# A hybrid decoder block on eight cores: six split weight tiles, scores on row halves, queries ahead of the scores

**Trace summary.** The page is one execution under the profiler, slowest core; times in us unless marked ns, Lnnn a source line. Parts: engine busy times, 40 slices in busy tenths (PEclk is TensorE's granted clock), DMA queues, the critical chain, the costliest instruction groups (busy, mean ns, idle before and its releaser), DMA issues. The chain is left out here.

```text
span 650.8 us, 8679 instructions; the slowest of 8 cores (642.3 to 650.8 us)
## 1 busy us (share of the span) xinstructions
PE 597.9 (92%) x3310; PEld 507.6 (78%) x3310; DVE 519.8 (80%) x806; ACT 377.1 (58%) x480; POOL 44.6 (7%) x61
## 2 busy tenths in 40 slices
PE   2999899999999999999999988789788999999995
PEld 1998888889788898898988966577567977887664
DVE  2734997896968968788689689699799868988886
ACT  5645772544444544446445555667587567866675
POOL 2223500100101001001010000000000000000000
PEclk9999999999999999999999989989999989999999
DMA  8810622614316124152251368899999935999991
GB/s 277 281 66 33 197 66 69 183 41 125 104 33 196 57 79 158 32 156 73 65 166 64 106 213 257 268 338 292 308 328 295 309 132 168 312 346 326 325 337 60
DMA packets 33530, 117.80 MB, mean 181 GB/s; under 512 B 4624, under 2 KB 4784, under 8 KB 33488
## 3 DMA queue, kind: packets, MB, share of 16 engines
q1 hardware_dynamic: 31104, 112.74, 54.2%
q0 software_dynamic: 2096, 3.83, 2.1%
q10 hardware_dynamic: 288, 0.68, 0.4%
HBM read 116.55 MB, written 0.52 MB: 180 GB/s over the span
## 5 line engine op out<-in xcount | busy, mean ns | idle before, releaser
L315 PE MATMUL ps<-h_t,w_hi 128*128 128x512 f32 (+1 forms) x608 | 176.9, 376 | 0.0
L293 DVE TENSOR_TENSOR w_lo<-w_raw,w_hi 128x1024 fp32r<-128x1024 f32 x132 | 159.6, 1220 | 17.0 <-ACT w_hi L288 16.0
L288 ACT ACTIVATE w_hi<-w_raw 128x1024 fp32r<-128x1024 f32 x138 | 143.3, 1054 | 34.6 <-DMA w_raw<-wt 20.9
L315 PEld LDWEIGHTS ps<-h_t,w_hi 128*128 128x128 f32 x608 | 110.1, 191 | 21.0
L315 PE MATMUL ps<-h_t,w_lo 128*128 128x512 f32 (+1 forms) x304 | 113.5, 373 | 0.0
L332 PE MATMUL ps<-h_t,w_hi 128*128 128x256 f32 (+2 forms) x384 | 94.3, 319 | 1.4 <-DVE w_lo L293 0.9
L315 PEld LDWEIGHTS ps<-h_t,w_lo 128*128 128x128 f32 x304 | 58.0, 191 | 11.0
L329 PE MATMUL ps<-h_t,w_lo 128*128 128x128 f32 (+2 forms) x384 | 65.0, 251 | 0.0
L332 PEld LDWEIGHTS ps<-h_t,w_hi 128*128 128x128 f32 x384 | 59.7, 191 | 2.6 <-DVE w_lo L293 1.1
L329 PEld LDWEIGHTS ps<-h_t,w_lo 128*128 128x128 f32 x384 | 61.0, 188 | 0.0
L293 DVE TENSOR_TENSOR w_lo<-raw_more,w_hi 128x1024 fp32r<-128x1024 f32 x42 | 50.4, 1221 | 9.8 <-ACT w_hi L288 9.6
(11 more groups left out here) (223 smaller groups left out, 1041.1 us busy)
## 6 DMA issues: line engine op xcount, KB each, us to landing
w_raw<-wt SPq DMA_DIRECT2D x151, 512.0 KB, 5.3
raw_more<-wt SPq DMA_DIRECT2D x52, 512.0 KB, 11.1
xin<-x SPq DMA_DIRECT2D x8, 512.0 KB, 13.8
row<-rows POOLq DMA_DIRECT2D x5, 512.0 KB, 9.7
mem_in<-mem SPq DMA_DIRECT2D x2, 512.0 KB, 12.3
u_acc<-rows POOLq DMA_DIRECT2D x2, 512.0 KB, 10.1
row<-rows ACTq DMA_DIRECT2D x1, 512.0 KB, 7.3
res<-x SPq DMA_DIRECT2D x1, 512.0 KB, 15.3
```

The source lines that it names most:

```text
L288: act.activation(weights(n)[HI], raw(n), ACT.Copy).then_inc(w_hi_done, 1)
L293: eng.tensor_tensor(lo, raw(n), hi.bitcast(F32), ALU.subtract).then_inc(w_lo_p if by_pool(n) else w_lo_v, 1)
L315: last = pe.matmul(o, w[a][:, kd * P:(kd + 1) * P], moving(i, kd, b), start=(kd == 0 and a == b), stop=(kd == KD - 1 and a == LO))
```

**Old kernel.**

- measured times: 655.34 us median (648.91, 655.43, 655.34)
- the profiled execution: 652.54 us; span of its slowest core 650.8 us
- TensorE matmul (PE): 597.9 us busy, 92% of the span
- VectorE (DVE): 519.8 us, 80%
- ScalarE (ACT): 377.1 us, 58%
- GpSimd (POOL): 44.6 us, 7%
- DMA: 117.80 MB, mean 181 GB/s
- chain that ended last, by engine: DMA 7%, DVE 5%, PE 1%, ACT 1%

**Computes.**

```python
def forgetting_attention(q, k, v, log_f):            # 16 heads of 64, blocks of 128 queries
    c = jnp.cumsum(log_f, axis=1).transpose(0, 2, 1)
    ...
        s = jnp.einsum("bqhd,bkhd->bhqk", q[:, q0:k_end], k[:, :k_end]).astype(jnp.float32) * scale
        decay = c[:, :, q0:k_end, None] - c[:, :, None, :k_end]
        s = jnp.where(causal, s + decay, -jnp.inf)
        p = jax.nn.softmax(s, axis=-1)
        outs.append(jnp.einsum("bhqk,bkhd->bqhd", p.astype(v.dtype), v[:, :k_end]))

def hybrid_mixer(h, ...):
    z = jnp.einsum("btd,de->bte", h, w_in)
    (a_b, a_c, a_u, q, k, v, f_logit, c_val, c_gate, g_a, g_b, g_c) = split_columns(z)
    y_a = (a_b * causal_depthwise_conv(a_c * a_u, conv_a)) @ w_out_a
    y_b = forgetting_attention(q, k, v, log_sigmoid(f_logit + b_forget)) @ w_out_b
    u = causal_depthwise_conv(c_val * jax.nn.sigmoid(c_gate), conv_c) + conv_c_bias
    y_c = jax.nn.silu(layer_norm(u, ln_c_gain, ln_c_bias)) @ w_out_c
    return (ga * y_a + gb * y_b + gc * y_c) @ w_o    # ga, gb, gc: sigmoid gates

x = x + hybrid_mixer(rms_norm(x), ...)
x = x + memory_cross_attention(rms_norm(x), ...)     # 4 heads of 128, 256 memory rows
x = x + swiglu_ffn(rms_norm(x), ...)                 # 2816 wide
return rms_norm(x, final_norm)
```

**Patch.** The ring of split tiles gets six slots for the whole run. A pair's scores take q and k of both heads as they lie (head 0 on partitions 0 to 63, head 1 on 64 to 127), in three passes of 64 rows, and a fourth product of 64 rows (kb, qb) adds the padding and forget-gate rows; the two heads alternate. The next pair's queries are computed ahead of the scores, and their sum stands in VectorE's order ahead of the row maxima. The sums of branch a on VectorE move ahead of the sigmoid of branch c's gate. The forget-gate rows are stored once in HBM (c_rows), in place of SBUF, and are loaded from there pair by pair. Several buffers share space in a new way.

```diff
@@ -90,11 +88,11 @@
 
 R_MIX, R_GATE_B, R_GATE_C, R_GATE_A, R_MEM, R_X, R_FF, R_OUT = range(8)
 
-RAW, SPLIT = 5, 4
+RAW, SPLIT = 5, 6
 AHEAD = SPLIT - 1
 
-RAW_MORE, SPLIT_MORE = RAW + 4, SPLIT + 1
-T_RAW, T_SPLIT = (T_OB // RAW + 1) * RAW, (T_OB // SPLIT + 1) * SPLIT
+RAW_MORE = RAW + 4
+T_RAW = (T_OB // RAW + 1) * RAW
 
 B_MEM = TB
 B_X1, B_X2, B_OUT = B_MEM + MB, B_MEM + MB + 1, B_MEM + MB + 2
...
@@ -123,7 +119,7 @@
     return n - few if n < start + few else max(n - more, start - 1)
 
 
-RAW_RING, SPLIT_RING = (RAW, RAW_MORE, T_RAW), (SPLIT, SPLIT_MORE, T_SPLIT)
+RAW_RING, SPLIT_RING = (RAW, RAW_MORE, T_RAW), (SPLIT, SPLIT, 0)
 
 
 def raw_slot(n):
...
@@ -191,33 +181,40 @@
...
-            split_more = sb("split_more", [P, 2, T], R32, scope=s2)
...
-        kh = [sb(f"kh{h}", [P, 2, T], R32) for h in range(2)]
+        kb = sb("kb", [P, T], R32)
         vh = sb("vh", [P, 2, TB, P], R32)
-        v_t = sb("v_t", [P, T])
         pt = sb("pt", [P, 2, TB, 2 * P], R32)
-        qh = [sb(f"qh{h}", [P, 2, P], R32) for h in range(2)]
+        qq = sb("qq", [P, 2, P], R32)
+        qb = sb("qb", [P, P], R32)
         prob = sb("prob", [P, 2, T])
+        c_st = pt[0:NH, 0, :, :].rearrange("p j t -> p (j t)").rearrange("p (s t) -> p s t", s=2)
+        c_rows = nc.dram_tensor("c_rows", (NH, 2, T), F32, kind="Internal").ap()
...
@@ -473,36 +471,40 @@
                 pool.dma_start(dst, rows[r:r + 1, :].to_broadcast([P, D])).then_inc(done, 16)
 
             pool.wait_ge(n_ready, TB)
-            load_row(R_GATE_B)
-
-
-            bias = slice(DH, QK_ROWS)
+
             pool.wait_ge(w_lo_p, POOL_TILES[T_F + 1])
+            pool.memset(kb[:, :].bitcast(F32), 0.0).then_inc(bias_rows, 1)
+            pool.memset(qb[:, :].bitcast(F32), 0.0).then_inc(q_rows, 1)
+            pool.wait_ge(bias_rows, 1)
+            pool.wait_ge(q_rows, 1)
             for h in range(2):
-                if h:
-                    pool.wait_ge(q_rows, 1)
-                pool.memset(kh[h][bias, ROWS, :].bitcast(F32), 1.0).then_inc(bias_rows, 1)
-                pool.wait_ge(bias_rows, h + 1)
-                pool.memset(qh[h][bias, ROWS, :].bitcast(F32), -1.0).then_inc(q_rows, 1)
-
-            pool.wait_ge(bias_rows, 2)
-            pool.wait_ge(q_rows, 2)
+                bias = slice(h * DH, h * DH + ROWS)
+                pool.memset(kb[bias, :].bitcast(F32), 1.0).then_inc(bias_rows, 1)
+                pool.memset(qb[bias, :].bitcast(F32), -1.0).then_inc(q_rows, 1)
+
+            pool.wait_ge(bias_rows, 3)
+            pool.wait_ge(q_rows, 3)
             for h in range(2):
-                pool.dma_start(kh[h][ROW_PAD:ROW_PAD + 1, ROWS, :], pad).then_inc(pad_in, 16)
-            splits.before(T_A[0] - AHEAD)
-
-
+                first = h * DH + ROW_PAD
+                pool.dma_start(kb[first:first + 1, :], pad).then_inc(pad_in, 16)
+            splits.before(T_PAIR - AHEAD)
+
+
+            pool.wait_ge(c_hi, 1)
+            pool.wait_ge(c_lo, 1)
+            pool.dma_start(c_rows, c_st.bitcast(F32)).then_inc(c_saved, 16)
             for e in range(PAIRS):
-                pool.wait_ge(*((s_ready, 2 * e) if e else (c_lo, 1)))
+                pool.wait_ge(*((s_ready, 2 * e) if e else (c_saved, 16)))
                 for h in range(2):
                     n = 2 * e + h
-                    pool.dma_start(kh[h][ROW_CK:ROW_CK + 2, ROWS, :].bitcast(F32),
-                                   c_st[n:n + 1, :, :].bitcast(F32)).then_inc(rows_in, 16)
-                    pool.dma_start(qh[h][ROW_CQ:ROW_CQ + 2, ROWS, :].bitcast(F32),
-                                   c_st[n:n + 1, :, OWN:].bitcast(F32)).then_inc(rows_in, 16)
-                if e + 1 < PAIRS:
-                    splits.before(T_V[e + 1] - AHEAD)
-
+                    ck, cq = h * DH + ROW_CK, h * DH + ROW_CQ
+                    pool.dma_start(kb[ck:ck + 2, :].bitcast(F32),
+                                   c_rows[n:n + 1, :, :]).then_inc(rows_in, 16)
+                    pool.dma_start(qb[cq:cq + 2, :].bitcast(F32),
+                                   c_rows[n:n + 1, :, OWN:]).then_inc(rows_in, 16)
+
+            pool.wait_ge(v_trans, PAIRS)
+            load_row(R_GATE_B)
             splits.before(T_GC + 2)
             pool.wait_ge(g_added, 1)
             load_row(R_GATE_C)
...
@@ -581,24 +583,27 @@
                 pe.wait_ge(cg_ready, e + 1)
                 last_tokens(T_A[e] + 2, psum[3][:, HALF:], P)
 
-            def scores(e, h):
-                pe.wait_ge(q_hi, 4 * e + 4)
-                pe.wait_ge(q_lo, 2 * e + 2)
-                pe.wait_ge(k_hi, 4 * e + 4)
-                pe.wait_ge(k_lo, 2 * e + 2)
+            def scores(e):
+
+                pe.wait_ge(q_hi, e + 1)
+                pe.wait_ge(q_lo, e + 1)
+                pe.wait_ge(k_hi, e + 1)
+                pe.wait_ge(k_lo, e + 1)
                 pe.wait_ge(pad_in, 32)
                 pe.wait_ge(rows_in, 64 * (e + 1))
-                if h == 0:
-                    if e:
-                        pe.wait_ge(o_lo, 2 * e)
-                    pe.wait_ge(ac_ready, e + 1)
-                else:
-                    pe.wait_ge(ab_ready, e + 1)
-                for i, o in enumerate(halves(psum[2 + h])):
-                    for plane, rows_used in ((STACK, slice(0, P)), (ROWS, slice(0, QK_ROWS))):
-                        pe.matmul(o, qh[h][rows_used, plane, :], kh[h][rows_used, plane, i * HALF:(i + 1) * HALF],
-                                  start=(plane == STACK), stop=(plane == ROWS and i == 0))
-                pe.matmul(psum[2 + h][:, OWN:], ident_r[:, :], mask_r[:, :], start=False, stop=True).then_inc(s_ready, 1)
+                if e:
+                    pe.wait_ge(o_lo, 2 * e)
+                pe.wait_ge(ac_ready, e + 1)
+                pe.wait_ge(ab_ready, e + 1)
+                for i in range(2):
+                    c = slice(i * HALF, (i + 1) * HALF)
+                    for a, b in PASSES:
+                        for h in range(2):
+                            pe.matmul(psum[2 + h][:, c], qq[head(h), a, :], kk[head(h), b, c], start=(a == b), stop=False)
+                    for h in range(2):
+                        pe.matmul(psum[2 + h][:, c], qb[head(h), :], kb[head(h), c], start=False, stop=(i == 0))
+                for h in range(2):
+                    pe.matmul(psum[2 + h][:, OWN:], ident_r[:, :], mask_r[:, :], start=False, stop=True).then_inc(s_ready, 1)
 
             def prob_transposes(e, h):
                 pe.wait_ge(p_ready, 2 * e + h + 1)
...
@@ -639,11 +644,9 @@
 
             pe.wait_ge(const_r, 2)
             for e in range(PAIRS):
-
-                scores(e, 0)
                 if e + 1 < PAIRS:
                     queries(e + 1)
-                scores(e, 1)
+                scores(e)
                 if e + 1 < PAIRS:
                     keys(e + 1)
                 else:
...
@@ -886,20 +889,12 @@
             def queries_hi(e):
                 splits.before(T_Q[e])
                 act.wait_ge(q_ready, e + 1)
-                for h in range(2):
-                    for copy in range(2):
-                        rounded(act, qh[h][head(copy), STACK, :], q_f[head(h), :], q_hi, DH ** -0.5)
+                rounded(act, qq[:, HI, :], q_f[:, :], q_hi, DH ** -0.5)
 
             def keys_hi(e):
                 splits.before(T_K[e])
                 act.wait_ge(gemm_done, T_K[e] + 1)
-                for h in range(2):
-                    rounded(act, kh[h][0:DH, STACK, :], psum[0][head(h), :], k_hi)
-
-            def keys_copy(e):
-                for h in range(2):
-                    act.wait_ge(k_hi, 4 * e + h + 1)
-                    rounded(act, kh[h][0:DH, ROWS, :], kh[h][0:DH, STACK, :].bitcast(F32), k_hi)
+                rounded(act, kk[:, HI, :], psum[0][:, :], k_hi)
 
             def values_out(e):
                 n = T_V[e]
...
@@ -917,10 +912,10 @@
 
             def gate_exp(e):
 
-                splits.before(T_C[e] + 1)
+                splits.before(T_A[e])
                 act.wait_ge(cg_ready, e + 1)
                 act.activation(c_sig[:, :], c_sig[:, :], ACT.Exp, scale=-1.0).then_inc(cg_exp, 1)
-                splits.before(T_A[e] + 2)
+                splits.before(T_A[e] + 3)
 
             splits.before(T_K[0] + 1)
             values_out(0)
...
@@ -1147,21 +1142,18 @@
                                  ALU.mult, ALU.add).then_inc(f_cum, 1)
 
             def queries_sum(e):
-                splits.before(T_Q[e])
                 v.wait_ge(gemm_done, T_Q[e] + 1)
                 two_part_sum(v, q_f[:, :], query_bank(e), P, q_ready)
 
             def queries_lo(e):
-                for h in range(2):
-                    v.wait_ge(q_hi, 4 * e + 2 * h + 1)
-                    v.scalar_tensor_tensor(qh[h][0:DH, ROWS, :], q_f[head(h), :], DH ** -0.5,
-                                           qh[h][0:DH, STACK, :].bitcast(F32), ALU.mult, ALU.subtract).then_inc(q_lo, 1)
+                v.wait_ge(q_hi, e + 1)
```

(70 more changed lines are left out.)

**Outcome.** Change in run time: -1.2%.

The changed kernel takes 646.31 us (median of 15), the kernel before 655.34 us (median of 15): ratio 0.9876, 95% interval 0.985 to 0.9902. The profiled execution took 646.98 us, and the span of its slowest core is 645.2 us.

The account below looks back on a forecast made before the run. TensorE was taken to bound the head pairs and the weight stream the part behind them. From 655.3 us, 4.6 us for the branch-sum wait and 4 us for weights gave 646.7, so 647 us, range 638 to 660.

Parts of the forecast that it names:

- The wait for the branch sum: In the head pairs, TensorE's seven waits for VectorE's last branch sum, 7.2 us, shrink under the next pair's queries: gain 4.6 us.
- the last pair, which has no queries to fill the time, keeps its 2.6 us: In the last head pair, no next queries cover the branch sum, so its 2.6 us wait was to stay.
- The weight stream: Behind the pairs, six split tiles free raw tiles earlier: under a third of 13.0 us of weight waits, 4 us gained.
- the one from a wait to a gain: Behind the pairs, a tile or two of lead was to turn 13.0 us of weight waits into 4 us gained.
- The scores on row halves: In each pair, sixteen 64-row matmuls run two side by side, cost staying about 1.9 us; given 70%.
- The trip of the forget-gate rows through HBM: It touches only the first pair and was allowed nothing in the sum.
- The strongest rival, the row halves one after the other, at 662 us,: In the pairs' scores, eight more matmuls per pair run serially, adding 15.2 us; slower by over 1% had chance 0.20.

**Why the time came out as forecast although terms of the sum were wrong.**

The main cause of the gain from 655.34 to 646.31 us is the order of the work inside the head pairs. Before, TensorE waited in each of seven pairs for the last branch sum a_y on VectorE, 7.2 us in all, with nothing else to do. With the next pair's queries ahead of the scores on TensorE and the branch sums ahead of the sigmoid on VectorE, 0.6 us stay. That order alone, put on the kernel before, cut the period of a pair from 42.53 to 41.53 us, started the gates, the work behind the last pair, at 372.4 instead of 379.0 us, and took 642.62 us where the kernel before took 655.99 us on the same chip. More than half of that last difference goes with the granted clock: on cores whose mean granted clock was 0.97 or more the mean span there was 642.7 us before, 636.7 us with the order alone and 636.6 us with the whole change.

**The wait for the branch sum: right cause, too small.** The forecast took 4.6 us for it, on the step that the last pair, which has no queries to fill the time, keeps its 2.6 us. That step failed: in the last pair the wait fell to 0.6 us, because the branch sums also moved ahead of the sigmoid's steps in VectorE's order. With the queries put back behind the scores, the seven waits came to 4.3 us, 0.6 us each, the last pair's among them, where the kernel before had 7.1 us on the same core; so the moved sums take away 2.8 us of waits, and the queries 3.7 us. The gates start 6.8 us earlier after the whole change than before (mean of the cores).

**The weight stream: wrong.** The forecast took 4 us for six split tiles, out of 13.0 us in which TensorE waited for weight remainders behind the pairs. Those waits did fall, to 4.8 us, but the wait for the convolution's sum u_acc rose from 1.9 to 7.5 us, and with two smaller ones the sum stayed (17.4 and 18.0 us). From the start of the gates to the end the mean core takes 267.6 us before and 267.6 us after, or 266.3 us on the six cores after whose mean granted clock was 0.975 or more. With the ring of four, later five slots put back into the changed kernel, the part behind the pairs took 264.2 us on the six cores at 0.98 or more, against 266.3 us with six slots. The granted clock of that stretch was 0.98 on the former cores and 0.96 on the latter, and two cores at 0.86 took 271.4 us there; by these an estimate is 0.5 us for each 0.01, so about 1 of the 2.1 us is the clock, and no gain of the six slots is left. The step that failed is the one from a wait to a gain: the DMA share is 0.9 to 1.0 in the two windows of 20 us shown from that stretch, and what one wait lost the others took up. That a full weight stream must do so was argued, not shown alone. What the six slots may bring stands at the front: with fewer, the gates started 4.5 us later in a kernel that was otherwise the changed one, and on cores whose mean granted clock was 0.97 or more it was 4.0 us slower (640.6 against 636.6 us). Part of that may be the place of GpSimd's split of one tile, which had to move with the ring; with the order alone, four and five slots started the gates only 0.7 us later than the whole change did.

So 4.6 + 4 us came out as 6.8 us at the start of the gates and 0 to 1.3 us behind them on the mean core. That the total came within a microsecond of the forecast was luck: terms that were too small, too large and left out made up for each other. The measured difference, 9.0 us between the medians, is that of the slowest core of each run, and it holds what the clock of that core did.

**The scores on row halves: right in kind, but not free.** The forecast gave 70% to two matmuls side by side, at no cost. The records show sixteen matmuls in 2.05 us where eight took 1.9 us, in couples that start 3 ns apart. The Trainium skill's "TensorEngine Tiling (Array Packing)", Key Properties, says that different tiles can execute their matmuls in parallel; this trace agrees. The same section of the Trainium skill says that a change of the tiling mode drains TensorE. It fits that the first couple is followed after 0.337 us where others take 0.23, and that the mask starts 0.32 us behind the last couple; before, with planes of 128 and 69 rows, the same two gaps were 0.24 and 0.23 us for the head that did not wait. The period with these planes is 41.90 us, and with the old ones in the same order 41.53 us, so the planes and what goes with them cost 0.37 us a pair, about 3 us in all, a third of the measured gain. The whole change still starts the gates no later than the order alone, because with the order alone the first score came 1.9 us later (79.2 against 77.3 us, mean of the cores) and the first pair took 1.1 us longer (43.0 against 41.9 us).

**The trip of the forget-gate rows through HBM: not nothing.** The forecast allowed it nothing. TensorE waits 0.6 to 1.2 us for the rows on four of the eight cores. The first score starts 2.7 us later, of which about 1.8 us are the queries now ahead of it. The rest is not the rows' alone, and its shares stay open: a wait for u_pad, which holds the values of branch c, grew from 0.5 to 2.1 us ahead of the first score, and behind it the granted clock stood at 0.50 (1.2 GHz) for 3.4 to 6.8 us.

**The strongest rival, the row halves one after the other, at 662 us,** did not come. Even with all four products of one head issued ahead of those of the other, a pair's period grew by 0.12 us only.

**What stays open.** With the order alone the kernel took 642.62 us and with the whole change 649.03 us on the same chip, and the gates start at nearly the same time (372.4 and 371.7 us). In its profile the whole change ran six of its eight cores at a mean granted clock of 0.934 to 0.941, with stretches at 0.81 behind the pairs, and the order alone none. Whether the change calls for the lower clock, or the chip's state at the time, is not settled: the kernel before had such cores in all of its seven executions on that chip, and in its profile on the first chip none. On cores at 0.97 or more the two kernels are alike (636.7 and 636.6 us). Nor is it settled in full why the part behind the pairs was 3.7 us shorter with the order alone (263.9 us) than in the kernel before (267.6 us, another chip): its granted clock there was 0.98 against 0.97, which by the estimate above is worth about 1 us.

**What to carry to other kernels.**

When an engine that bounds a stage waits for the same small result in every round, first put work that is ready ahead of the wait, and move the result forward in its engine's queue; here that alone reached the gain of the whole change, and it needed no memory. More slots in a ring can shorten the waits they are named in, but where the weight stream is full, sum all waits of the stretch before and after: if only the names change, nothing is won. Compare kernels on cores with the same granted clock before a difference of medians is read as work. Check each term of a sum on its own stretch of the trace, since a right total can hide two wrong terms.

**What the runs showed of the hardware.**

- Matmuls of 64 rows on the two row halves ran side by side, also when four of one half stood in the program ahead of four of the other: 16 of 512 columns took 2.17 us, against 2.05 us when alternating. Records of line 602 of the second head then stand ahead of the first head's product of line 603, out of the program's order (six of line 602 come first, where the program issues three).
- The granted clock of TensorE differed between the cores in one execution: a mean of 0.934 to 0.941 on six cores and 0.98 on two. The stretch from 560 to 620 us was at 0.81 on core 3, where 60 us held 236 matmuls, and at 1.00 on core 7, where they held 253 of the same work.
- Behind a wait of 2.1 us ahead of the first scores, TensorE's granted clock stood at 0.50 (1.2 GHz) on core 4 from 69.2 to 76.0 us, and was 1.00 before and behind that stretch. From 69.7 to 75.6 us TensorE was busy for 5.87 us and its records show 28 matmuls; in the kernel before, at 1.00, 34 fall into the same 5.9 us, in 4.35 us of busy time.
